# The first norm's factor moved behind the projections, in a two-block kernel on one core

## The diff under test

TensorE turns the unscaled x once, as its tiles arrive, and the gain alone is multiplied in when hi and lo are made, in two halves of the tokens. The root factor of each token is worked out meanwhile and multiplied into results: a row of it (`r_row`, spread over the partitions by four small matmuls) into each xbc tile in PSUM ahead of its convolution and into v when VectorE takes it out of PSUM, and a column of it (`rtok`) into dt and into the activation of z. The residual stream takes the turned x from the same banks (`x_kept_a`, `x_kept_b`, on VectorE). The loads of x and of the first weights are interleaved, only the gain's parameters are loaded ahead of them, the rounding of the second job's weights and of the first job of the memory, and the scaling of `mem`, go to ScalarE. The diff, cut to its core:

```diff
-KV_BY_ACT = KV_AT[1:]
+HI_BY_ACT = [1] + KV_AT
...
-    [("params0", 1), ("xn", DT), ("params1", 2), ("mem1", 4), ("x", DT), ("xbcT", XS + GROUPS), ("dtT", 1), ("acs", 1), ("acsT", 1), ("cb", 2)]
+    [("gain", 1), ("xa", 4), ("xb", 2), ("params0", 1), ("x_root", 1), ("params1", 2), ("mem1", 4), ("xbcT", XS + GROUPS), ("dtT", 1), ("acs", 1), ("acsT", 1), ("cb", 2)]
...
-            for m in range(TT):
+            def x_load(m):
+
                 sp.dma_start(x_nat[:, m, :], A["x"][0][m * P:(m + 1) * P, :]).then_inc(in_x[m], 16)
+
+            def first_weights(k0, k1, done):
+
+                sp.dma_start(w_raw[:, 0, k0:k1, :], w_cols("w_in", XBC0)(0)[:, k0:k1, :]).then_inc(done, 16)
+
+            for m in range(TT - 1):
+                x_load(m)
+            first_weights(0, 2, w_first[0])
+            x_load(TT - 1)
+            first_weights(2, 4, w_first[1])
+            first_weights(4, 6, w_loaded[0])
+            first_weights(6, 8, w_loaded[0])
...
-            for kind, i in FRONT[:2]:
-                front_load(kind, i)
+            front_load(*FRONT[1])
+            load_params(sp, 0, 1, in_small[0], behind=1)
...
-                if j == KV_AT[0]:
-                    pool.wait_ge(t_ready, TASKS["xn"] + DT)
-                if j in KV_BY_ACT:
-                    pool.wait_ge(kv_rounded, KV_BY_ACT.index(j) + 1)
+                if j in HI_BY_ACT:
+                    pool.wait_ge(kv_rounded, HI_BY_ACT.index(j) + 1)
                 elif j:
...
+            def x_T(b, m, k):
+
+                c = k % 2 * 2 * P + m % 2 * P
+                return nc.tensor.transpose(b[:, c:c + P], x_nat[:, m, k * P:(k + 1) * P], ident[:])
+
+            pe.wait_ge(pool_chain, 2)
+            pe.wait_ge(in_gain, 16)
+            nc.tensor.transpose(bank(TASKS["gain"])[:, 0:DT], p_rows[0:DT, 0, :], ident[0:DT, 0:DT]).then_inc(t_ready, 1)
+            first_half = [bank(TASKS["xa"] + i) for i in range(4)]
+            for m in range(2):
+                pe.wait_ge(in_x[m], 16)
+                for k in range(DT):
+                    last = x_T(first_half[k // 2], m, k)
+                    if m and k % 2:
+                        last.then_inc(t_ready, 1)
+            pe.wait_ge(in_x[2], 16)
+            for k in range(4):
+                x_T(g_bank[:, 2 + k // 2, :], 2, k)
+            pe.wait_ge(in_x[3], 16)
+            for k in range(4):
+                last = x_T(g_bank[:, 2 + k // 2, :], 3, k)
+                if k % 2:
+                    last.then_inc(xb_ready, 1)
+            for i in range(2):
+                b = bank(TASKS["xb"] + i)
+                for k in (4 + 2 * i, 5 + 2 * i):
+                    for m in (2, 3):
+                        last = x_T(b, m, k)
+                last.then_inc(t_ready, 1)
+
+            def params_0():
+
+                pe.wait_ge(in_small[0], 16 * (len(PARAM_SETS[0]) - 1))
+                n = SET_ROWS[0]
+                nc.tensor.transpose(bank(TASKS["params0"])[:, 0:n], p_rows[0:n, 0, :], ident[0:n, 0:n]).then_inc(t_ready, 1)
+
+            def root_of_x():
+
+                pe.wait_ge(x_rstd, 1)
+                b = bank(TASKS["x_root"])
                 for m in range(TT):
-                    last = nc.tensor.transpose(b[:, m * P:(m + 1) * P], xn_nat[:, m, k * P:(k + 1) * P], ident[:])
+                    last = nc.tensor.matmul(b[:, m * P:(m + 1) * P], rtok[:, m:m + 1].to_broadcast([P, P]), ident[:],
+                                            start=True, stop=True)
                 last.then_inc(t_ready, 1)
-
-            for k in range(4):
-                xn_T(k)
...
+                        pe.wait_ge(xa_lo, k + 1)
                         pe.wait_ge(nlo_ready, k + 1)
                         for f in range(2):
                             ws = slice(f * P, (f + 1) * P)
                             for q, (ww, xx) in enumerate(((wts[0], x_hi), (wts[0], x_lo), (wts[1], x_hi))):
                                 last = nc.tensor.matmul(g_bank[:, 2 * (j % 2) + f, :], ww[:, k, ws], xx[:, k, :],
                                                         start=(k == 0 and q == 0), stop=(k == KT - 1 and q == 2))
-                        if k < DT - 4:
-                            xn_T(k + 4)
+                        if k == 5:
+                            params_0()
+                        elif k == 6:
+                            pe.wait_ge(const_ready, 1)
+                            root_of_x()
                     last.then_inc(w_used, 1)
                     continue
+                if j == 1:
+                    pe.wait_ge(h_tile, 6)
...
+            for k in range(DT):
+                c = k % 2 * 2 * P
+                if k < 4:
+                    act.wait_ge(xb_ready, k // 2 + 1)
+                    b = g_bank[:, 2 + k // 2, :]
+                else:
+                    b = ready(TASKS["xb"] + k // 2 - 2)
+                copy(x_hi[:, k, 2 * P:T], b[:, c:c + 2 * P], col["mix_norm"](k)).then_inc(nhi_ready, 1)
+            act.wait_ge(w_loaded[1], 32)
+            nc.scalar.activation(w_hi[:, 1], w_raw[:, 1], ACT.Copy).then_inc(kv_rounded, 1)
+            for m in (2, 3):
+                act.wait_ge(in_x[m], 16)
+                link(nc.scalar.activation(x_sq[:, 1, :], x_nat[:, m, :], ACT.Square, accum_out=mstat[:, 8 + m:9 + m]))
+            act.wait_ge(const_ready, 1)
+            act.wait_ge(x_squared, 2)
+            nc.scalar.activation(mstat[:, 12:16], mstat[:, 8:12], ACT.Sqrt, bias=eps[:, 0:1], scale=1.0 / D).then_inc(x_std, 1)
 
             act.wait_ge(in_mem1, 16)
             for m in range(MT):
                 link(nc.scalar.activation(m_lo[:, 4 * m:4 * m + 4, :].rearrange("p a b -> p (a b)"), mem1[:, m, :], ACT.Square,
                                           accum_out=mstat[:, m:m + 1]))
             nc.scalar.activation(mstat[:, 2:4], mstat[:, 0:2], ACT.Sqrt, bias=eps[:, 0:1], scale=1.0 / D).then_inc(mem1_sq, 1)
+            i = TASKS["params0"]
+            link(copy(cols[:, DT:SET_ROWS[0]], ready(i)[:, DT:SET_ROWS[0]]))
+            act.nop().then_inc(t_free[BANK[i]], 1)
+            act.nop().then_inc(cols_ready, 1)
+            i = TASKS["x_root"]
+            link(copy(r_row[:], ready(i)))
+            act.nop().then_inc(t_free[BANK[i]], 1)
+            act.nop().then_inc(r_ready, 1)
+            act.wait_ge(x_rstd, 2)
+            for m in range(MT):
+                copy(mem1[:, m, :], mem1[:, m, :], mstat[:, 4 + m:5 + m]).then_inc(mem1_n, 1)
...
-                for k in range(DT):
-                    if k == 6:
-                        silu(1)
-                    i = TASKS["x"] + k
-                    b = ready(i)
-                    copy(hT[:, k, :], b).then_inc(h_tile, 1)
-                    act.wait_ge(h_tile, k + 1)
-                    act.nop().then_inc(t_free[BANK[i]], 1)
+                silu(1)
...
-            def raw_pair(j):
-                act.wait_ge(w_used, j + 1)
-                for f in range(2):
-                    r = raw_n[0]
-                    if r >= 2:
-                        act.wait_ge(d_ready, r - 1)
-                    last = copy(raw[:, f, PAD:PAD + T], g_bank[:, 2 * (j % 2) + f, :])
-                    last.then_inc(raw_ready, 1)
-                    raw_n[0] += 1
-                act.wait_ge(raw_ready, raw_n[0])
-                act.nop().then_inc(g_free[j % 2], 1)
...
-                for b in range(2):
-                    ins = nc.scalar.activation(zs[:, 2 * b:2 * b + 2, i * WC:(i + 1) * WC],
-                                               g_bank[:, 2 * (j % 2) + b, :].rearrange("p (m c) -> p m c", m=2), ACT.Silu)
+                act.wait_ge(raw_ready, 8)
+                for m in range(TT):
+                    ins = nc.scalar.activation(zs[:, m, i * WC:(i + 1) * WC],
+                                               g_bank[:, 2 * (j % 2) + m // 2, m % 2 * WC:(m % 2 + 1) * WC], ACT.Silu, scale=rtok[:, m:m + 1])
...
-            v.tensor_scalar(xn_nat[:, 3, :], x_nat[:, 3, :], mstat[:, 19:20], None, ALU.mult).then_inc(xn_ready, 1)
+            dve.wait_ge(cols_ready, 1)
+
+            def x_rest_a(k):
+
+                c = k % 2 * 2 * P
+                dve.wait_ge(xa_hi, k // 2 * 2 + 2)
+                b = ready(TASKS["xa"] + k // 2)[:, c:c + 2 * P]
+                v.scalar_tensor_tensor(x_lo[:, k, 0:2 * P], b, col["mix_norm"](k), x_hi[:, k, 0:2 * P].bitcast(F32),
+                                       ALU.mult, ALU.subtract).then_inc(xa_lo, 1)
+
+            def second_half(i):
+                return g_bank[:, 2 + i, :] if i < 2 else ready(TASKS["xb"] + i - 2)
+
+            def x_rest_b(k):
+
+                c = k % 2 * 2 * P
+                dve.wait_ge(nhi_ready, k // 2 * 2 + 2)
+                v.scalar_tensor_tensor(x_lo[:, k, 2 * P:T], second_half(k // 2)[:, c:c + 2 * P], col["mix_norm"](k),
+                                       x_hi[:, k, 2 * P:T].bitcast(F32), ALU.mult, ALU.subtract).then_inc(nlo_ready, 1)
+
+            def x_kept_a(i):
+
```

(171 more changed lines are left out.)

## What the kernel has to compute

```python
def rmsnorm(x, g):
    y = x * lax.rsqrt(jnp.mean(x * x, axis=-1, keepdims=True) + EPS)
    return y * g

def hybrid_mixer(u, w_in, conv_w, conv_b, dt_bias, a_log, ...):   # u = rmsnorm(x, mix_norm)
    proj = u @ w_in                                    # (512, 3600)
    z, xbc, dt_raw, v = jnp.split(proj, ...)           # 1024, 1536, 16, 1024 columns
    xbc = silu(causal_depthwise_conv(xbc, conv_w, conv_b))
    dt = softplus(dt_raw + dt_bias)
    ...
    y = ssd_chunked(...) * silu(z)
    y_pool = multi_scale_pool(v, pool_w, pool_scale)
    return concatenate([rmsnorm(y, ssd_norm), y_pool]) @ w_out

h = x + hybrid_mixer(rmsnorm(x, mix_norm), ...)
h = h + memory_cross_attention(rmsnorm(h, xattn_norm), rmsnorm(mem, mem_norm), ...)
...
```

## Where the time went without the edit

| | |
|---|---|
| median of three executions | 1644.0 us (1643.99 to 1644.29) |
| profiled execution, its time and its span | 1643.81 us, 1642.1 us |
| busy, share of the span: TensorE | 1617.6 us, 99% |
| VectorE | 1054.8 us, 64% |
| GpSimd | 1049.2 us, 64% |
| ScalarE | 665.8 us, 41% |
| 0 to 16 us: TensorE busy, DMA share, GB/s | 4.08 us, 0.92, 319 |
| 160 to 250 us: TensorE busy, VectorE busy | 90.00 us, 62.64 us |

### Profiler output for the unedited kernel

The page is one execution under the profiler, slowest core; times in us unless marked ns, Lnnn a source line. Parts: engine busy times, 40 slices in busy tenths (PEclk is TensorE's granted clock), DMA queues, the critical chain, the costliest instruction groups (busy, mean ns, idle before and its releaser), DMA issues.

```text
span 1642.1 us, 23827 instructions
## 1 busy us (share of the span) xinstructions
PE 1617.6 (99%) x8765; PEld 1382.4 (84%) x8765; DVE 1054.8 (64%) x1641; ACT 665.8 (41%) x1167; POOL 1049.2 (64%) x793
## 2 busy tenths in 40 slices
PE   7999999999999999999999999999999999999998
PEld 5898897888988999999988888886878778877887
DVE  5323948774647745745657997999646786556624
ACT  5432237421324523623534455665313245555301
POOL 7676674467657784784765888787468653334664
PEclk9999999999999999999999999999999999999999
DMA  6333432323343242342334233222243322111231
GB/s 213 117 116 103 130 102 95 112 81 99 103 154 103 78 129 77 103 129 78 94 112 125 83 101 103 78 77 78 77 154 95 94 76 78 52 52 52 77 116 64
DMA packets 188347, 162.59 MB, mean 99 GB/s; under 512 B 7636, under 2 KB 184400, under 8 KB 187728
## 3 DMA queue, kind: packets, MB, share of 16 engines
q1 hardware_dynamic: 188040, 161.10, 31.3%
q10 hardware_dynamic: 200, 0.06, 0.0%
HBM read 155.87 MB, written 4.23 MB: 97 GB/s over the span
## 4 chain that ended last, share of the span: by engine, by line
PE 89%; DVE 7%; ACT 2%; POOL 1%; issue 1%; DMA 1%; DVEq 0%; SPq 0%; ACTq 0%; POOLq 0%
PE g_bank L1069 51%; PE g_bank L1448 10%; PE g_bank L1103 6%; PE g_bank L1093 5%; DVE t_bank L3224 2%; PE g_bank L1511 2%; PE t_bank L1448 2%; PE t_bank L1795 2%; PE g_bank L1665 1%; PE t_bank L1807 1%; PE t_bank L1394 1%; PE t_bank L1784 1%; PE t_bank L1596 1%; PE t_bank L1430 1%; PE g_bank L1647 1%
## 5 line engine op out<-in xcount | busy, mean ns | idle before, releaser
L835 POOL TENSOR_TENSOR w_lo<-w_raw,w_hi 128x512 fp32r<-128x512 f32 x264 | 369.5, 1431 | 5.5
L818 POOL TENSOR_SCALAR w_hi<-w_raw 128x2048 fp32r<-128x2048 f32 x67 | 132.8, 1982 | 365.7 <-PE g_bank L1069 151.4
L1069 PE MATMUL g_bank<-x_hi,w_hi 128*128 128x512 f32 (+1 forms) x912 | 362.8, 398 | 0.6 <-DVEq L2668 0.2
L1069 PE MATMUL g_bank<-x_hi,w_lo 128*128 128x512 f32 (+1 forms) x912 | 353.7, 388 | 0.0
L1069 PE MATMUL g_bank<-x_lo,w_hi 128*128 128x512 f32 (+1 forms) x912 | 353.5, 388 | 0.0
L1069 PEld LDWEIGHTS g_bank<-x_hi,w_hi 128*128 128x128 f32 x912 | 171.3, 188 | 38.4 <-issue 4.8
L1069 PEld LDWEIGHTS g_bank<-x_hi,w_lo 128*128 128x128 f32 x912 | 171.2, 188 | 34.9
L1069 PEld LDWEIGHTS g_bank<-x_lo,w_hi 128*128 128x128 f32 x912 | 171.4, 188 | 33.7 <-issue 1.4
L3224 DVE SCALAR_TENSOR_TENSOR t_bank<-hc,cols,t_bank 128x512 f32<-128x512 f32 x280 | 187.0, 749 | 4.5 <-DVE hc L3208 2.7
L969 POOL TENSOR_TENSOR w_lo<-w_raw,w_hi 128x512 fp32r<-128x512 f32 x100 | 127.4, 1310 | 67.6 <-ACT w_hi L2315 67.6
L1069 PE MATMUL g_bank<-y_hi,w_hi 128*128 128x512 f32 x288 | 113.5, 394 | 0.0
(11 more groups left out here) (575 smaller groups left out, 4001.4 us busy)
## 6 DMA issues: line engine op xcount, KB each, us to landing
w_raw<-w_gate_up SPq DMA_DIRECT2D x44, 512.0 KB, 5.1
w_raw<-a_w_in SPq DMA_DIRECT2D x44, 512.0 KB, 4.3
w_raw<-b_w_in SPq DMA_DIRECT2D x38, 512.0 KB, 4.5
w_raw<-w_in SPq DMA_DIRECT2D x28, 512.0 KB, 4.7
w_raw<-w_kv SPq DMA_DIRECT2D x16, 512.0 KB, 4.1
w_raw<-w_out_mix SPq DMA_DIRECT2D x16, 512.0 KB, 6.3
w_raw<-w_down SPq DMA_DIRECT2D x16, 512.0 KB, 4.5
w_raw<-a_w_out SPq DMA_DIRECT2D x16, 512.0 KB, 4.3
```

What stands on the lines that cost most here:

```text
L818: nc.gpsimd.tensor_scalar(w_hi[:, par], w_raw[:, par], 1.0, 0.0, ALU.mult, ALU.add).then_inc(pool_chain, 1)
L835: last = nc.gpsimd.tensor_tensor(w_lo[:, par, s], w_raw[:, par, s], w_hi[:, par, s].bitcast(F32), ALU.subtract)
L1069: last = nc.tensor.matmul(g_bank[:, 2 * pair + f if banks is None else banks[f], 0:n], ww[:, k0 + k, ws], xk, start=(k == 0 and q == 0), s ...
```

## On the chip

About level: a run takes 0.25% more time than it did.

The kernel after takes 1648.17 us (1646.16 to 1649.05, 11 runs), the kernel before 1643.9 us beside it: a ratio of 1.0025, 95% interval 1.0018 to 1.0033. The forecast of 1640.7 us had the wrong sign.

What follows compares the result with a forecast made beforehand. TensorE was taken to bound the kernel where the change acts, from 12.34 to 250 us. 6.0 us won at the front less a new z wait of 2.7 gave 3.3 us, so 1640.7 us, range 1637.0 to 1644.2.

Steps and rivals of the forecast that it cites:

- The front: Start of the kernel up to the third projection: its first product at 47.4 for 53.35 us, 6.0 us won.
- the z wait: New wait of TensorE at the second z projection, whose bank VectorE frees late: 2.7 us lost.
- four multiplies of 1.8 us a pair: VectorE's added work on v before the fourth pair's end, put near 204.9 us.
- longer dt chain: More VectorE work on dt, counted with the multiplies toward the fourth pair's end near 204.9 us.
- 2 us of VectorE's waits: Waits on VectorE taken off the added multiplies and dt chain before the fourth pair's end: 2 us less.
- The forecast's 204.9 us: When VectorE would end the fourth v pair; the second z projection wants that bank at 202.2 us.
- strongest opposite case: GpSimd slows VectorE's multiplies and the starting rounding chain waits: z wait 8 us, front wins 3, 1649 us; slower 0.11.
- The start: First product on TensorE near 12.0 us and not near 16.0: 4.0 us won.
- The 2.0 us charged for slow first products: First ten products on TensorE at the slow pace of the first turns, 0.2 us more each: 2.0 us lost.
- 6.6: TensorE's lead in us after the second projection, before VectorE gives some back.
- gave back 0.6 us: VectorE's multiplies ahead of the conv tiles, about 0.8 us each, four before the third projection's bank is free.

## Review

### Why the prediction had the wrong sign

**Main cause.** v's results used to be copied out of PSUM by ScalarE; now VectorE takes them out, with a multiply, ahead of each of the pool's four windows (the running sums over the results of one v job). VectorE's queue becomes longer than the time that TensorE gives it, the banks of the third and the fourth v job come free late, and TensorE waits 3.95 and 1.86 us ahead of the first two z jobs. The clock falls behind the first wait and makes the first z job 1.7 us longer, which by itself cost nothing here: the second z job has to wait for its bank until 206.2 us in any case. From the turning of dt to the second z job TensorE took 46.4 us before (155.87 to 202.24) and takes 54.1 us now (152.38 to 206.52): 7.8 us lost. The front had won 3.5 by then, which leaves 4.3. With ScalarE's copies put back and v's factor left out, the kernel takes 1641.62 us; with v's move alone made in the kernel before, 1651.57 us against 1644.27.

**The step that failed: the z wait, forecast at 2.7 us, cost 7.8.** The forecast placed it at the second z job alone. It had VectorE done with taking the fourth v job out of its banks 6.2 us later than VectorE had come to the fourth window in the kernel before: four multiplies of 1.8 us a pair and about 1 us of longer dt chain, less 2 us of VectorE's waits, with the windows themselves at the length that they had. Counted from the turning of dt, it came 11.0 us later (42.8 us before, 53.9 now). The multiplies (1.8 us a pair) and the dt chain (1.1 us) were sized well. The windows were not: the first two take 10.6 and 11.8 us where they took 6.7 and 9.3, the third 13.3 for 15.7, together 4.2 us more. And of the 2 us of waits only 0.7 went; VectorE's wait for ScalarE's copy of the decay sums stayed (VectorE's timeline, in the kernel before and in the kernel after):

```profile
181.66 0.60 DVE L2822 TENSOR_TENSOR dtd<-dtd,dt__105 128x64 f32<-128x64 f32 x1 [1.25 <-ACT cdec L2081]
```
```profile
189.34 0.23 DVE L2898 TENSOR_TENSOR dtd<-dtd,dt__106 128x64 f32<-128x64 f32 x1 [1.24 <-ACT cdec L2112]
```

The forecast's 204.9 us for that moment lies near the measured 206.2 by luck: it was reckoned in the times of the kernel before, and by the turning of dt the kernel after is 3.5 us ahead of them. From the forecast gain of 3.3 us to the loss of 4.3 us it is 7.6 us, of which 5.1 lie here and 2.5 at the front.

The same small instruction of the first window, in the kernel before and in the kernel after (VectorE's timeline):

```profile
164.84 0.18 DVE L2802 TENSOR_TENSOR acc<-acc,raw 128x16 f32<-128x16 f32 x1
```
```profile
164.22 1.79 DVE L2878 TENSOR_TENSOR acc<-acc,raw 128x16 f32<-128x16 f32 x1
```

And GpSimd's split of the next weights, in the kernel before and in the kernel after:

```profile
167.57 2.16 POOL L818 TENSOR_SCALAR w_hi<-w_raw 128x2048 fp32r<-128x2048 f32 x1 [4.48 <-PE g_bank L1069]
```
```profile
164.08 1.90 POOL L835 TENSOR_SCALAR w_hi<-w_raw 128x2048 fp32r<-128x2048 f32 x1 [4.49 <-PE g_bank L1089]
```

GpSimd starts its split with TensorE's progress, 3.49 us earlier than before, as TensorE does. VectorE starts the dt chain 3.49 us earlier too, but comes to the window only after 1.1 us more of the chain and 1.8 us of multiply. So the first window, whose sums had run in GpSimd's pause (163.1 to 167.57), now lies for the most part in the split: 0.18 us of work takes 1.79. The Trainium skill states this on the page "SBUF — State Buffer", section "Who interferes with whom": a VectorE instruction with two SBUF inputs contends with a GpSimd instruction that reads SBUF, because its second input comes through a read interface that the two engines share, and the shared pair is an exclusive lock. This trace agrees: the windows' sums, with both inputs in SBUF, are the ones that swell, while the multiplies of the xbc tiles, with one input in PSUM, take 0.70 us each in all twelve, also in the middle of a split (VectorE's and GpSimd's timelines of the kernel after):

```profile
62.00 0.70 DVE L2823 TENSOR_TENSOR g_bank<-g_bank,r_row 128x512 f32<-128x512 f32 x1 [1.54 <-PE g_bank L1089]
```
```profile
59.83 5.06 POOL L890 TENSOR_TENSOR w_lo<-w_raw,w_hi 128x512 fp32r<-128x512 f32 x4
```

The multiplies of v take 0.69 us each on average (5.5 us for eight), but six of the eight lie in GpSimd's pauses. The multiplies push, and the windows pay. That they push is shown: with v's move alone made in the kernel before the first two windows took 10.7 and 11.9 us, and in the kernel after with ScalarE's copies put back and v's factor left out 8.8 and 9.9. That the swelling comes from the overlap with GpSimd was read from the traces, not tested by a run of its own.

**The way to a slower time was named, for another reason.** The forecast's strongest opposite case was a z wait of 8 us with a front that wins 3: 1649 us. The measured 7.8, 3.5 and 1648.2 us lie close to it. But the forecast gave a slower time little chance (0.11), and it blamed GpSimd slowing the multiplies. In the kernel after, those were not slowed; the windows between them were. So the nearness of the numbers is luck.

**VectorE's queue counts whoever frees the bank.** With ScalarE copying v out and VectorE multiplying in place, the kernel still took 1645.96 us, since ScalarE's copy of the third v job stands behind the rounding of the second window's sums and so waits for VectorE; without the multiplies it took 1641.62 us. The two were not parted cleanly: the multiplies in place take up to 1.78 us for 0.69.

**The front: forecast 6.0 us, measured 5.07 at the third projection and 3.49 at the turning of dt.** The start was sized well: first product at 12.23 us for 12.0. The 2.0 us charged for slow first products were wrong, since the first six took 1.47 us (12.23 to 13.70); TensorE reached the memory's first keys 7.5 us ahead (39.70 for 47.22), not 6.6. What failed came after. The forecast saw that VectorE's multiplies ahead of the convolutions hold the third projection's bank, and gave back 0.6 us for it; 2.4 us went, in a wait of 2.56. And it had nothing for the clock: behind the pause it is granted at 0.60 on average for 4.2 us, which costs another 1.6. Here is TensorE's clock behind the two long waits (stretch, length, busy us of each engine, PEclk, DMA share, GB/s):

```profile
48.30:52.50 4.20, 4.20 (x14) 3.38 (x15) 0.00 (x0) 3.82 (x7) 0.49 (x1) 0.60 0.58 149
192.00:204.60 12.60, 12.60 (x94) 12.46 (x92) 12.33 (x14) 1.26 (x2) 8.23 (x5) 0.86 0.73 244
```

With the factor left out of the xbc tiles as well, the kernel took 1638.87 us, 2.75 less than with v's part alone undone, and the turning of dt came at 149.43 us and not at 152.11. The wait at the third projection was then still 1.10 us, so the multiplies account for some 1.5 of its 2.56 us.

### What to carry to other kernels

Moving a multiply behind a matmul puts it on the engine that empties PSUM: sum that engine's whole queue between the two jobs that share a bank, for every bank, not only the last. Do not add new instructions to old durations: when a queue slips against GpSimd's, its instructions with two SBUF inputs can swell several times. A wait of TensorE can cost more than its length when the clock falls behind it, as at the third projection here (2.56 us and another 1.6); where the next wait takes up the slow stretch, as at the second z job, it does not.

### What the runs showed of the hardware

In the kernel after, a pause of 2.56 us (45.7 to 48.28 us) was followed by 128x512 matmuls at a spacing of 0.43 us for 0.23, from 49.4 to about 52.2 us; a pause of 3.95 us gave a first z job of 13.2 us for 11.5; a pause of 1.86 us ahead of the second gave no fall (granted 1.00 from 206.5 to 218.3 us), nor did one of 1.10 us, with the factor left out of xbc (granted 1.00 from 46.9 to 50.9 us). Of the two levels, 0.43 us is 1.2 GHz and 0.23 us is 2.4 GHz.

A VectorE multiply of a 128x512 PSUM tile by an SBUF row took 0.70 us in all twelve xbc tiles, beside GpSimd's split or without it; the same multiply with both inputs in SBUF, in the run where VectorE multiplied v in place, took 0.68 us without and 1.78 us beside it.
